# Hybrid encoder layer on one core: half of the router's input is turned by VectorE from a DRAM read-back instead of by TensorE

**Trace summary.** One profiled execution on the slowest core, in us unless ns is written; L12 is line 12 of the kernel. 1 busy time (PEld: TensorE's weight loads), 2 busy tenths in 40 slices (PEclk: granted clock), 3 DMA queues, 4 the chain that ended last, 5 costly groups with the idle time before them and its releaser, 6 DMA issues. The chain is left out here.

```text
span 1466.5 us, 18852 instructions
## 1 busy us (share of the span) xinstructions
PE 1449.0 (99%) x6930; PEld 1228.0 (84%) x6930; DVE 1213.4 (83%) x1039; ACT 816.8 (56%) x781; POOL 348.0 (24%) x165
## 2 busy tenths in 40 slices
PE   9999999999999999999999999999999999999997
PEld 8878888888888888888888888888888888888885
DVE  5688998798757767256899999999999999999996
ACT  6323223223542223144577878777787777777786
POOL 1000001000005200011355324453244423454110
PEclk9999999999999999999999999999999999999999
DMA  7210232722355155767999999999999999999998
GB/s 240 59 43 0 67 81 67 260 86 86 108 184 175 51 171 194 251 212 275 344 377 378 388 379 392 384 383 381 381 395 381 382 385 381 390 385 382 381 394 334
DMA packets 188923, 388.26 MB, mean 265 GB/s; under 512 B 9323, under 2 KB 88491, under 8 KB 180172
## 3 DMA queue, kind: packets, MB, share of 16 engines
q1 hardware_dynamic: 180924, 361.39, 67.6%
q0 software_dynamic: 7952, 26.22, 6.1%
HBM read 348.78 MB, written 38.80 MB: 264 GB/s over the span
## 5 line engine op out<-in xcount | busy, mean ns | idle before, releaser
L1268 DVE TENSOR_TENSOR expert_lo<-expert_raw,expert_hi 128x2048 fp32r<-128x2048 f32 (+1 forms) x285 | 589.7, 2107 | 30.5 <-ACT expert_hi L849 28.9
L849 ACT ACTIVATE expert_hi<-expert_raw 128x2048 fp32r<-128x2048 f32 (+1 forms) x285 | 500.4, 1774 | 92.7 <-PE ps L1868 89.3
L1866 PE MATMUL ps<-expert_hi,slot_tokens_T_hi 128*128 128x512 f32 (+1 forms) x768 | 289.3, 377 | 0.3 <-DVE slot_tokens_T_lo L1268 0.3
L1868 PE MATMUL ps<-expert_hi,slot_tokens_T_lo 128*128 128x512 f32 (+1 forms) x768 | 285.3, 372 | 0.0
L1867 PE MATMUL ps<-expert_lo,slot_tokens_T_hi 128*128 128x512 f32 (+1 forms) x768 | 285.0, 371 | 0.0
L1866 PE MATMUL ps<-hT_hi,w_hi 128*128 128x512 f32 x576 | 226.1, 393 | 1.0 <-DVE hT_lo L1280 1.0
L1868 PE MATMUL ps<-hT_hi,w_lo 128*128 128x512 f32 x576 | 224.2, 389 | 0.0
L1867 PE MATMUL ps<-hT_lo,w_hi 128*128 128x512 f32 x576 | 224.1, 389 | 0.0
L791 POOL DMA_INDIRECT slot_tokens<-tok_rows,pieces_to_gather x60 | 193.0, 3217 | 25.2 <-issue 13.7
L1868 PEld LDWEIGHTS ps<-expert_hi,slot_tokens_T_lo 128*128 128x128 f32 x768 | 144.2, 188 | 20.4
L1866 PEld LDWEIGHTS ps<-expert_hi,slot_tokens_T_hi 128*128 128x128 f32 x768 | 144.8, 189 | 19.3 <-DVE slot_tokens_T_lo L1268 0.5
(11 more groups left out here) (336 smaller groups left out, 1889.8 us busy)
## 6 DMA issues: line engine op xcount, KB each, us to landing
expert_raw<-in_w_gate SPq DMA_DIRECT2D x64, 1024.0 KB, 8.6
expert_raw<-in_w_up SPq DMA_DIRECT2D x64, 1024.0 KB, 10.0
expert_raw<-in_w_down SPq DMA_DIRECT2D x64, 1024.0 KB, 7.9
expert_raw<-in_w_gate SPq DMA_DIRECT2D x32, 768.0 KB, 7.7
expert_raw<-in_w_up SPq DMA_DIRECT2D x32, 768.0 KB, 7.7
expert_raw<-in_w_down SPq DMA_DIRECT2D x32, 768.0 KB, 7.2
w_raw<-in_w_in SPq DMA_DIRECT2D x36, 512.0 KB, 4.8
gate_in<-gate_spill SPq DMA_DIRECT2D x22, 512.0 KB, 3.7
```

Of the source, the lines that this page charges most:

```text
L849: nc.scalar.activation(out, src, ACT.Copy, **scale).then_inc(s, 1)
L1268: V.tensor_tensor(out, src, high_part.bitcast(F32), ALU.subtract).then_inc(s, 1)
L1866: nc.tensor.matmul(out, a[0], b[0], start=first, stop=False)
L1868: return nc.tensor.matmul(out, a[1], b[0], start=False, stop=last)
```

**Old kernel.**

| what | value |
|---|---|
| time, median of 3 runs (range) | 1469.23 us (1467.55 to 1470.59) |
| the profiled execution, its own time | 1468.31 us |
| its span in the profile | 1466.5 us |
| TensorE matmuls | 1449.0 us busy (99% of the span), 6930 |
| VectorE | 1213.4 us (83%), 1039 |
| ScalarE | 816.8 us (56%), 781 |
| GpSimd | 348.0 us (24%), 165 |
| DMA | 388.26 MB, mean 265 GB/s |

**Computes.**

```python
x = x + (g_a * y_a + g_b * y_b) @ w_o          # x2
h = rmsnorm(x, norm2_g)                        # tok
aff = softmax(h @ router_w)                    # one row of 16 for each token
gate, idx = top_k(aff.T, cap)                  # per expert
xs = h[idx]
ye = (silu(xs @ w_gate[e]) * (xs @ w_up[e])) @ w_down[e] * gate
x = x + scatter_add(idx, ye)
y = rmsnorm(x, norm_f_g)
```

**Change tried.** The first 512 columns of each tile of `x2` are stored to `acc_dram` as soon as they are made, in stores of their own. For each tile the sync engine's queue reads them back in four transfers, one for each 128 columns, each to 32 partitions, so that VectorE's transpose of 32x32 blocks (`turn_rows`) gives the turned tile. The router's weights and `norm2` for these columns are loaded in the matching order. The 32 TensorE transposes of the first halves are gone, and ScalarE and VectorE split these blocks from SBUF, not from PSUM. The second halves are turned as before. Residual rows of the second halves use three places, not four, and the turned tiles are laid out by tile first.

```diff
+        X2Q = at("x2_quarters", 150, [P, 512])
+        X2_TURNED = at("x2_turned", 72, [P, 2, KD, P])
+        TURNED_LATE = {TT - 2: at("x2_turned0", 148, [P, 4, P]), TT - 1: at("x2_turned1", 144, [P, 4, P])}
-        X2T = (at("x2_T_hi", 160, [P, KD, 2, P], F32R), at("x2_T_lo", 72, [P, KD, 2, P], F32R))
+        X2T = (at("x2_T_hi", 160, [P, 2, KD, P], F32R), at("x2_T_lo", 72, [P, 2, KD, P], F32R))
...
+        def residual_place(n):
+
+            return n % 4 if n < TT else (n - TT) % 3
...
+        def turned_place(t):
+
+            return TURNED_LATE[t][:] if t in TURNED_LATE else X2_TURNED[:, t % 2, 0:4, :]
...
+            def load_quarters(t):
+                if t == 0:
+                    sp.wait_ge(x2_ready, TT)
+                    sp.wait_ge(acc_stored, 16 * TT)
+                else:
+                    sp.wait_ge(rows_by_dve, TT + t)
+                for q in range(4):
+                    sp.dma_start(X2Q[32 * q:32 * q + 32, :].rearrange("p (g c) -> p g c", c=P),
+                                 acc_dram[t * P:(t + 1) * P, q * P:(q + 1) * P].rearrange("(g p) c -> p g c", p=32)
+                                 ).then_inc(gin_in[3], 16)
...
             for n in range(4, 2 * TT):
                 load_residual(n)
+                if n >= TT + 2:
+                    load_quarters(n - TT - 2)
 
             sp.wait_ge(x2_mm, TT + LT)
             for count in range(EARLY, IN_SECOND_HALF):
                 load_expert(sp, FIRST[count], 0, count)
+            load_quarters(TT - 2)
+            load_quarters(TT - 1)
...
             for t in range(TT):
+                pool.wait_ge(x2_ready, t + 1)
+                pool.dma_start(acc_dram[t * P:(t + 1) * P, 0:512], X2[:, t, 0:512]).then_inc(acc_stored, 16)
+            pool.wait_ge(acc_stored, 16 * TT)
+            for t in range(TT):
                 pool.wait_ge(x2_ready, TT + t + 1 if t < TT - 1 else WO_DONE)
-                pool.dma_start(acc_dram[t * P:(t + 1) * P, :], X2[:, t, :]).then_inc(acc_stored, 16)
+                pool.dma_start(acc_dram[t * P:(t + 1) * P, 512:D], X2[:, t, 512:D]).then_inc(acc_stored, 16)
...
             def x2T_high(h, t):
-                act.wait_ge(x2T_mm, x2T_count(h, t))
                 if t >= 2:
                     act.wait_ge(logits_mm, 2 * (t // 2) - 1)
-                high(X2T[0][:, 4 * h:4 * h + 4, t % 2, :],
+                if h == 0:
+                    act.wait_ge(rows_by_dve, TT + t + 1)
+                    high(X2T[0][:, t % 2, 0:4, :], turned_place(t), hT_hi)
+                    return
+                act.wait_ge(x2T_mm, t + 1)
...
+            def turn_rows(t):
+                dve.wait_ge(gin_in[3], QUARTERS_IN + 64 * (t + 1))
+                if 2 <= t < TT - 2:
+                    dve.wait_ge(logits_mm, 2 * (t // 2) - 1)
+                V.transpose(turned_place(t), X2Q[:].rearrange("p (n k) -> p k n", k=4)).then_inc(rows_by_dve, 1)
...
             add_residual(1, 0)
+            turn_rows(0)
             for t in range(1, TT):
                 if t < TT - 1:
                     add_residual(1, t)
...
                     norm_rows(t - 1)
                 else:
                     last_residual(0)
+                if t < TT - 2:
+                    turn_rows(t)
                 x2T_low(0, t)
+                if t == TT - 3:
+                    turn_rows(TT - 2)
+                elif t == TT - 2:
+                    turn_rows(TT - 1)
...
             for t in range(TT - 1):
                 second_half(t)
-                if t == 1:
-                    x2_T(0, 0)
                 if t > 0:
                     x2_T(1, t - 1)
-                    x2_T(0, t)
             LAST = TT // 2 - 1
             last_part(0, {4: lambda: logits_T(LAST - 1, range(KD), x2T_count(1, TT - 3)),
-                          5: lambda: x2_T(1, TT - 2),
-                          7: lambda: x2_T(0, TT - 1)})
+                          5: lambda: x2_T(1, TT - 2)})
```

More of the change, by code:

```diff
@@ L254, in hybrid_encoder_kernel @@
         a_step, v_step = sem("act_step"), sem("dve_step")
-        squares, roots, scaled = sem("squares"), sem("roots"), sem("x_scaled")
+        squares, roots, rows_by_dve = sem("squares"), sem("roots"), sem("rows_by_dve")
         var_ready = sem("var_ready")
@@ L485, in landed_of, with residual_uses, residual_done_by @@
             return e * (16 * (NB // RAWS)) + 16 * ((n - SKIPPED) // RAWS + 1)
+        def residual_place(n):
+            return n % 4 if n < TT else (n - TT) % 3
+        def residual_uses(n):
+            return GIN_USES[residual_place(n)] + sum(residual_place(m) == residual_place(n) for m in range(n + 1))
+        def residual_done_by(n):
+            before = [m for m in range(n) if residual_place(m) == residual_place(n)]
+            return before[-1] + 1 if before else 0
         def wo_slot(n):
@@ L500, in x2T_count @@
             return X2T_ORDER.index((h, t)) + 1
+        QUARTERS_IN = 16 * (GIN_USES[3] + 2)
+        SMALL_IN = 16 * 6
+        def turned_place(t):
+            return TURNED_LATE[t][:] if t in TURNED_LATE else X2_TURNED[:, t % 2, 0:4, :]
         WO_DONE = 2 * TT + 1
@@ L547, in _ @@
             for s, i, j in UNITS:
+                if (s, i, j) == (1, 0, 0):
+                    sp.wait_ge(small_in, 16)
+                    at_router, at_norm = where["router"][0], where["norm2"][0]
+                    for q in range(4):
+                        sp.dma_start(SM[32 * q:32 * q + 32, at_router:at_router + 4 * E].rearrange("p (k e) -> p k e", e=E),
+                                     small[:, at_router + q * E:at_router + (q + 1) * E].rearrange("(p k) e -> p k e", k=4)
+                                     ).then_inc(small_in, 16)
+                    sp.dma_start(SM[:, at_norm:at_norm + 4],
+                                 norm2_g[:, 0:512].rearrange("o (p k) -> (o p) k", k=4)).then_inc(small_in, 16)
                 if (s, i, j) == (2, 0, 0):
@@ L658, in load_residual @@
                 h, t = n // TT, n % TT
-                ge(sp, x2_ready, n - 3)
-                sp.dma_start(XRES[n % 4][:], seq_rows(t)[:, h * 512:(h + 1) * 512]).then_inc(gin_in[n % 4], 16)
+                b = residual_place(n)
+                ge(sp, x2_ready, residual_done_by(n))
+                sp.dma_start(XRES[b][:], seq_rows(t)[:, h * 512:(h + 1) * 512]).then_inc(gin_in[b], 16)
+            def load_quarters(t):
[4 more added lines that the diff above has]
+                    sp.wait_ge(rows_by_dve, TT + t)
+                for q in range(4):
+                    sp.dma_start(X2Q[32 * q:32 * q + 32, :].rearrange("p (g c) -> p g c", c=P),
+                                 acc_dram[t * P:(t + 1) * P, q * P:(q + 1) * P].rearrange("(g p) c -> p g c", p=32)
+                                 ).then_inc(gin_in[3], 16)
             for n in range(3, 2 * KD):
@@ L692, in _ @@
                     sp.wait_ge(tok_ready, TT)
-                    sp.wait_ge(acc_stored, 16 * TT)
+                    sp.wait_ge(acc_stored, 32 * TT)
                 elif count == BEFORE_GATHER:
@@ L807, in _ @@
                 pool.wait_ge(tok_stored[i], 16 * TT // 2)
-            pool.wait_ge(acc_stored, 16 * TT)
+            pool.wait_ge(acc_stored, 32 * TT)
             pool.wait_ge(x2_mm, WO_DONE)
@@ L1081, in x2T_high @@
             def x2T_high(h, t):
-                act.wait_ge(x2T_mm, x2T_count(h, t))
                 if t >= 2:
                     act.wait_ge(logits_mm, 2 * (t // 2) - 1)
-                high(X2T[0][:, 4 * h:4 * h + 4, t % 2, :],
+                if h == 0:
[3 more added lines that the diff above has]
+                act.wait_ge(x2T_mm, t + 1)
+                high(X2T[0][:, t % 2, 4 * h:4 * h + 4, :],
                      PS[:, 4 + 2 * (t % 2) + h, :].rearrange("p (k n) -> p k n", n=P), hT_hi)
             def last_x2T_high(part):
-                act.wait_ge(x2T_mm, 2 * TT + part)
-                high(X2T[0][:, KD // 2 + 2 * part:KD // 2 + 2 * part + 2, 1, :],
+                act.wait_ge(x2T_mm, TT + part)
+                high(X2T[0][:, 1, KD // 2 + 2 * part:KD // 2 + 2 * part + 2, :],
                      PS[:, 7 - part, 0:Q].rearrange("p (k n) -> p k n", n=P), hT_hi)
@@ L1273, in scale_rows @@
                 steps.then(V.reciprocal(RSTD[:, t:t + 1], RSTD[:, t:t + 1]))
-                V.tensor_scalar(X[:, t, :], X[:, t, :], RSTD[:, t:t + 1], None, ALU.mult).then_inc(scaled, 1)
+                V.tensor_scalar(X[:, t, :], X[:, t, :], RSTD[:, t:t + 1], None, ALU.mult).then_inc(rows_by_dve, 1)
             def hT_low(g):
@@ L1598, in add_residual @@
                 dve.wait_ge(x2_mm, n + 1)
-                dve.wait_ge(gin_in[n % 4], 16 * (GIN_USES[n % 4] + n // 4 + 1))
-                V.tensor_tensor(X2[:, t, h * 512:(h + 1) * 512], PS[:, t if h == 0 else t % 2, :], XRES[n % 4][:],
+                dve.wait_ge(gin_in[residual_place(n)], 16 * residual_uses(n))
```

(28 more changed lines are left out.)

**After the run.** New time over old: 1.012, so slower.

| what | before | after |
|---|---|---|
| time, median (range) | 1469.34 us (1467.55 to 1470.59, 4 runs) | 1487.33 us (1484.35 to 1489.15, 4 runs) |
| ratio, 95% interval | | 1.012 (1.0108 to 1.0132) |
| the profiled execution, its own time | 1468.31 us | 1486.90 us |
| span of the profiled execution | 1466.5 us | 1485.1 us |
| start of TensorE's turn of `affinity_wide` | 688.42 us | 707.48 us |

The change made the kernel slower by 18.0 us, and nearly all of it arises between 620 and 707 us: the turning of `affinity_wide` (what the softmax leaves of the router's products), TensorE's first work after those products, moved by 19.1 us, and the span by 18.6 us. The two traces are 0.6 us apart at 620 us, and what follows the turning takes as long as before, 778 us.

A forecast was written before the change was run, and what follows sets the result against it. It held that TensorE never waits in this stage, so what it saves or loses moves the end as much. Stalls of 7.5 plus 4 less 3 us saved gave +8.5 us, about 1477 us, range 1466 to 1484.

The forecast's parts named there:

- The direction and the path: Router stage: slower by over 0.2%, chance 0.7; the new path is long and stands in VectorE's order of work.
- the second stall: Near the router stage's end: two turns almost back to back, reads behind three expert loads, 3 to 5 us more.
- 32 transposes fewer save 3.2 us: TensorE in the router stage: one transpose costs about 0.1 us, so 32 fewer are worth about 3.2 us.
- The prediction's best case: Stores and read-backs land in about 2 us each, stalls vanish: 1466 us; faster by over 0.2% had chance 0.2.
- The first read-back makes TensorE wait about 7.5 us: Before the router's first product: split ready near 649.8, a stall of 6 to 7 us, about 1 us before it.
- In the middle tiles the round trip fits: Middle tiles of the router stage: the store and read-back fit into the period; no cost entered the sum.
- The last two turns cost 3 to 5 us more: Last two tiles: turns almost back to back, reads behind three expert loads, 3 to 5 us; 4 in the sum.

**Why the prediction was wrong.**

The kernel became slower by 18.0 us, from 1469.34 to 1487.33 us. The prediction had 1477 us with a range up to 1484 us (its terms add up to 1477.7). The direction and the path were right. Two terms failed: the second stall was put at 3 to 5 us and took 8.2 us, and the slower clock of TensorE behind the stalls, 4 to 5 us, was not in the sum at all.

The main cause is that VectorE waits, in program order, for data that go to DRAM and come back, and that TensorE runs dry behind it. With the turns fed from SBUF, so that VectorE waited for no read-back while all stores, read-backs and turns stayed, the kernel took 1469.16 us, as long as before the change. The terms, read from the trace of the kernel after, add up: TensorE's new waits of 16.3 us, plus about 5 us for work at half clock, less 3.2 us of transposes, make some 18 us.

Term by term:

- **32 transposes fewer save 3.2 us: right as a term, but there was nothing to win by it.** Each costs 0.1 us of TensorE's time in the trace of the kernel before. With the turns fed from SBUF, TensorE still waited 3.5 us for VectorE, which has eight turns of 1.08 us more to do. The prediction's best case, 1466 us if the stalls vanished, gave VectorE's added work no price; with the stalls gone the kernel took 1469.16 us.
- **The first read-back makes TensorE wait about 7.5 us: right in the sum, with some luck in its parts.** TensorE waited 8.1 us: 0.5 and 2.1 us before its transposes and 5.5 us before the first router product, where the prediction had about 1 us and then 6 to 7 us. The first turn was forecast near 639.5 us and came at 642.0, mostly because the last first half was summed by 634.1 and not by 631.3 us; the low parts that the router's product needs were forecast for 649.8 us and came at 651.5. With only the first tile's read-back made early, these waits fell to 2.5 us and the time to 1481.18 us.
- **In the middle tiles the round trip fits: right.** From the second to the sixth tile VectorE's waits for the read-backs are 0.2 us in all.
- **The last two turns cost 3 to 5 us more: this step failed in its size.** The wait was 8.2 us. The prediction saw that the reads stand behind three loads of expert weights, but allowed only a few microseconds for all of it. The loads, 3 MB, took 9.4 to 9.7 us each to land, and the read-back of the seventh tile began 5 us after the last of them was issued. The seventh turn started 8.8 us after its read-back began; at the first turn that took 4.1 us. With the last two tiles' read-backs issued ahead of the loads, the seventh turn came 4.1 us earlier, TensorE waited 4.2 us, and the kernel took 1482.60 us, 4.7 us less. The Trainium skill (DMA: Bandwidth & Descriptors, Queues, rings and completion order) says that each DMA engine takes the descriptors of one queue in the order of its ring. The landings fit this, at most 7.2 us behind the loads and 3.6 us ahead of them, but do not prove it: stores of another queue took 7.4 and 7.6 us beside the loads, so the loads may as well have filled the DMA engines for everyone.
- **The clock has no term: a step that was missing.** Around TensorE's waits of 2.1, 5.5 and 8.2 us the granted clock fell to 0.50 of full speed, which is 1.2 GHz, and the products behind the two longer waits ran at that rate: sixteen router products took 3.4 us instead of 1.9 us. With products of no use that filled the waits, the clock stayed at 1.00 and the kernel took 1482.18 us, 5.2 us less, although the data still had to be waited for; about 1 us of this is a read-back that landed sooner, which may be chance. The trace of the kernel before had this price on a small scale: its granted clock was 0.92 and 0.91 in the two stretches of 10 us from 680 to 700 us, where TensorE waited 2.7 us for the softmax. The Trainium skill (TensorE: Matmul & The Clock Gate, What's actually happening) describes half rate as the default state, which activity lifts; the rows agree, with 0.50 behind the two longer waits and 1.00 where the waits were filled.

With 4 us more at the second wait and 4 to 5 us for the clock, the prediction's own sum would have come to about 1486 us.

Not tried: both read-backs moved at once, two buffers for the rows that are read back, and turns at another place in VectorE's order. How much of the loss these would take away is open.

**What to carry to other kernels.**

Price a trip through DRAM by what stands behind its wait in program order, and not by its bytes. Here a store took 3.4 us to land and four small transfers back took 4.1 us, and TensorE stood still because VectorE's later work waited behind them. Look for what is issued just before a read that is waited for: here three loads of 1 MB, which nobody waited for yet, made the wait 4 us longer. Look also whether the change itself puts them there: before it these loads went out at 651 us, after it at 673 us, because the engine that issues them came to them only behind six read-backs. And when TensorE is the engine that runs dry, price the slower clock after the wait as well; here it added a quarter to a third of the wait itself.

**What the runs showed of the hardware.**

- An fp32 product of 128x128 shows as two records and takes 0.23 us at full clock (88 records of 44 products in 9.98 us), while a 128x128 transpose on TensorE is one record and takes 0.10 us (8 in 0.79 us). Whoever sizes a filler by the time of one record makes it twice too long: with 44 and 62 such products the fillers outlasted the waits by some 5 us each.
- VectorE's turn of 128x512 fp32 in 32x32 blocks takes 1.08 us, half of the 2.15 us of 128x1024, so between these two sizes its cost goes by columns. Four TensorE transposes of the same data take 0.4 us, and their result in PSUM was split from there (`x_T_hi<-ps`), with no copy between.
- The granted clock can fall after TensorE is back at work: it was still 1.00 in TensorE's wait of 2.1 us and when the work behind it began at 643.7 us, and 0.50 from 645.2 us on.
